# Latent attention: query tiles of 128 rows, rotation of four heads at once

**Profile.** The page is one execution under the profiler, slowest core; times in us unless marked ns, Lnnn a source line. Parts: engine busy times, 40 slices in busy tenths (PEclk is TensorE's granted clock), DMA queues, the critical chain, the costliest instruction groups (busy, mean ns, idle before and its releaser), DMA issues.

```text
span 1780.2 us, 21638 instructions
## 1 busy us (share of the span) xinstructions
PE 1735.8 (98%) x8291; PEld 1392.7 (78%) x8291; DVE 1027.0 (58%) x1433; ACT 696.6 (39%) x1122; POOL 85.5 (5%) x89
## 2 busy tenths in 40 slices
PE   7999999999999999988999999999999999999998
PEld 6778888688888888866657877888888887978776
DVE  5799453465555542476775534655554437366685
ACT  6222541543333322333653342533332213165564
POOL 1000000000000000033550000000000000000000
PEclk9999999999999999988999999999999998999999
DMA  6277334222222232210012212222223231320201
GB/s 200 72 247 226 114 123 145 69 94 96 94 94 94 94 102 93 84 58 16 25 48 99 96 42 71 95 94 94 94 94 112 83 112 59 108 77 24 72 25 47
DMA packets 155702, 164.20 MB, mean 92 GB/s; under 512 B 2966, under 2 KB 151887, under 8 KB 155375
## 3 DMA queue, kind: packets, MB, share of 16 engines
q1 hardware_dynamic: 155008, 162.51, 28.2%
q0 software_dynamic: 240, 0.53, 0.2%
q10 hardware_dynamic: 383, 0.19, 0.0%
HBM read 159.81 MB, written 3.15 MB: 92 GB/s over the span
## 4 chain that ended last, share of the span: by engine, by line
PE 92%; DVE 5%; ACT 1%; issue 1%; POOL 1%; DMA 0%; SPq 0%; DVEq 0%; ACTq 0%
PE bank L891 90%; PE bank L1279 1%; DVE w_lo L2032 1%; DMA x_nat<-in_x_dram 0%; ACT w_hi L1561 0%; DVE cv L2142 0%; PE bank L1519 0%; PE bank L954 0%; ACT mla_p_b L1561 0%; PE bank L1547 0%; DVE mla_k L2465 0%; DVE mla_k L2464 0%; POOL mla_q L868 0%; POOL sq L867 0%; POOL mla_q L869 0%
## 5 line engine op out<-in xcount | busy, mean ns | idle before, releaser
L891 PE MATMUL bank<-h_hi,w_hi 128*128 128x512 f32 (+1 forms) x1464 | 577.9, 395 | 6.7 <-DVE w_lo L2032 2.7
L891 PE MATMUL bank<-h_lo,w_hi 128*128 128x512 f32 (+1 forms) x1464 | 571.9, 391 | 0.0
L891 PE MATMUL bank<-h_hi,w_lo 128*128 128x512 f32 (+1 forms) x1464 | 571.8, 391 | 0.0
L2032 DVE TENSOR_TENSOR w_lo<-w_raw,w_hi 128x2048 fp32r<-128x2048 f32 (+3 forms) x142 | 290.1, 2045 | 294.8 <-ACT w_hi L1561 294.5
L1561 ACT ACTIVATE w_hi<-w_raw 128x2048 fp32r<-128x2048 f32 (+3 forms) x142 | 239.6, 1689 | 383.9 <-PE bank L891 378.4
L891 PEld LDWEIGHTS bank<-h_hi,w_hi 128*128 128x128 f32 (+1 forms) x1464 | 275.9, 188 | 71.6 <-issue 9.1
L891 PEld LDWEIGHTS bank<-h_hi,w_lo 128*128 128x128 f32 (+1 forms) x1464 | 275.8, 188 | 58.5
L891 PEld LDWEIGHTS bank<-h_lo,w_hi 128*128 128x128 f32 (+1 forms) x1464 | 275.9, 188 | 57.9 <-issue 1.4
L891 PE MATMUL bank<-g_hi,w_hi 128*128 128x512 f32 x352 | 136.9, 389 | 0.0
L891 PE MATMUL bank<-g_lo,w_hi 128*128 128x512 f32 x352 | 136.9, 389 | 0.0
L891 PE MATMUL bank<-g_hi,w_lo 128*128 128x512 f32 x352 | 136.9, 389 | 0.0
(11 more groups left out here) (356 smaller groups left out, 2142.4 us busy)
## 6 DMA issues: line engine op xcount, KB each, us to landing
w_raw<-in_ffn_w_up_dram SPq DMA_DIRECT2D x44, 1024.0 KB, 5.1
w_raw<-in_ffn_w_down_dram SPq DMA_DIRECT2D x16, 1024.0 KB, 5.1
w_raw<-in_w_in_dram SPq DMA_DIRECT2D x13, 1024.0 KB, 5.3
w_whole<-in_xa_wkv_dram SPq DMA_DIRECT2D x12, 1024.0 KB, 5.6
w_whole<-in_w_ada_dram SPq DMA_DIRECT2D x12, 1024.0 KB, 7.6
w_raw<-in_xa_wq_dram SPq DMA_DIRECT2D x8, 1024.0 KB, 5.2
w_raw<-in_xa_wo_dram SPq DMA_DIRECT2D x8, 1024.0 KB, 5.2
w_raw<-in_pc_w_in_dram SPq DMA_DIRECT2D x6, 1024.0 KB, 5.3
```

The lines of the kernel that those rows point to most:

```text
L891: return nc.tensor.matmul(o, w, v, start=start, stop=stop, **kw)
L2032: return tt(lo_, v, hi.bitcast(f32), SUB)
```

**Old kernel.**

| what | value |
|---|---|
| time, median of 3 runs | 1781.86 us (1780.68 to 1782.56) |
| time of the profiled execution | 1781.96 us, span 1780.2 us |
| TensorE busy | 1735.8 us, 98% of the span |
| VectorE busy | 1027.0 us, 58% |
| ScalarE busy | 696.6 us, 39% |
| GpSimd busy | 85.5 us, 5% |
| chain that ended last | TensorE 92%, VectorE 5%, ScalarE 1%, GpSimd 1% |

**Reference program.**

```python
def apply_rope(x, cos, sin):
    half = x.shape[-1] // 2
    c = cos.astype(x.dtype)
    s = sin.astype(x.dtype)
    x1, x2 = x[..., :half], x[..., half:]
    return jnp.concatenate([x1 * c - x2 * s, x1 * s + x2 * c], axis=-1)

def mla_attention(h, cos, sin, w_dq_dkv, q_norm_g, w_uq, kv_norm_g, w_ukv, w_o):
    b, t, _ = h.shape
    c = h @ w_dq_dkv
    cq, ckv, k_pe = jnp.split(c, [Q_LORA, Q_LORA + KV_LORA], axis=-1)
    q = (rmsnorm(cq, q_norm_g) @ w_uq).reshape(b, t, MLA_HEADS, QK_NOPE + QK_ROPE)
    q_nope = q[..., :QK_NOPE]
    q_pe = apply_rope(q[..., QK_NOPE:], cos[:, :, None, :], sin[:, :, None, :])
    kv = (rmsnorm(ckv, kv_norm_g) @ w_ukv).reshape(b, t, MLA_HEADS, QK_NOPE + V_HEAD)
    k_nope, v = kv[..., :QK_NOPE], kv[..., QK_NOPE:]
    k_pe = apply_rope(k_pe, cos, sin)
    nb = t // Q_BLOCK
    kpos = jnp.arange(t)

    def block(args):
        qn, qp, i = args
        s = (jnp.einsum("bqhd,bkhd->bhqk", qn, k_nope)
             + jnp.einsum("bqhr,bkr->bhqk", qp, k_pe)).astype(jnp.float32) * MLA_SCALE
        qpos = i * Q_BLOCK + jnp.arange(Q_BLOCK)
        s = jnp.where(kpos[None, :] <= qpos[:, None], s, NEG)
        p = jax.nn.softmax(s, axis=-1).astype(v.dtype)
        return jnp.einsum("bhqk,bkhd->bqhd", p, v)

    qn_b = q_nope.reshape(b, nb, Q_BLOCK, MLA_HEADS, QK_NOPE).transpose(1, 0, 2, 3, 4)
    qp_b = q_pe.reshape(b, nb, Q_BLOCK, MLA_HEADS, QK_ROPE).transpose(1, 0, 2, 3, 4)
    o = lax.map(block, (qn_b, qp_b, jnp.arange(nb)))
    o = o.transpose(1, 0, 2, 3, 4).reshape(b, t, MLA_HEADS * V_HEAD)
    return o @ w_o
```

**Change tried.** Weights of the queries are loaded in four slabs of four heads, and while they are split they are put in order: all plain columns, then all rotated columns. Three tiles of 128 rows serve four heads: A and B hold the plain rows of two heads each, C the rotated rows of all four. VectorE evicts C once, shuffles it once on 128 partitions, and GpSimd multiplies it by cosines and sines once for four heads; the sum of the two products is done by VectorE, per head, into the head's query. Rotation of a group of heads is issued a pair of heads before its first scores. Key, value and query tiles come in the order of MLA_TILES, so the second half of the key tiles lies between the first query tiles and the first scores. The latents' squares are made on ScalarE, each into its own buffer, and TensorE adds them up in its column sums; those of the key and value latent stand inside the last slab of the down-projection. Angles are made on 128 partitions instead of 32. Weights and transposes of the attention get other buffers. The diff is cut to its core:

```diff
-          ("down0", 12), ("dq", 3), ("ukv", 2), ("uq", 8), ("mla_o", 4), ("wq1", 4), ("wo1", 4), ("up1", 22),
+          ("down0", 12), ("dq", 3), ("ukv", 2), ("uq", 4), ("mla_o", 4), ("wq1", 4), ("wo1", 4), ("up1", 22),
...
+        q_turn, q_swap = sq
...
+        MLA_TILES = [(_kind, _i) for _kind, _r in (("K", range(4)), ("V", range(8)), ("A", range(1)), ("C", range(1)),
+                                                   ("K", range(4, 8)), ("B", range(1)), ("C", range(1, 2))) for _i in _r]
+        for _g in range(1, 4):
+            MLA_TILES += [("A", _g), ("B", _g)] + ([("C", _g + 1)] if _g < 3 else [])
+        MLA_BANK = {("A", 0): 4, ("C", 0): 5, ("K", 4): 0, ("K", 5): 6, ("K", 6): 7, ("K", 7): 0, ("B", 0): 4, ("C", 1): 5}
...
+        LATENT_SQ = {"ckv": [lk[:, 8, :], lk[:, 9, :]], "cq": [lk[:, 10, :], lk[:, 11, :], sq[1][:, :]]}
...
-            squares("ckv")
-            pool.wait_ge(squares_ready, POOLED.index("ckv") + 1)
+
             pool.wait_ge(q_base, 1)
+            pool.wait_ge(sin_done, 2)
             k_, t_ = kpe_raw[64:96, :], fb[0][64:96, :]
             link(nc.gpsimd.tensor_tensor(t_, t_, r_sin[64:96, :], MUL))
             link(nc.gpsimd.tensor_tensor(k_, k_, r_cos[64:96, :], MUL))
             nc.gpsimd.tensor_tensor(k_, k_, t_, ADD).then_inc(k_rotated, 1)
-            pool.wait_ge(k_rotated, 1)
-            squares("cq")
-
-            for h in range(MH):
-                pool.wait_ge(q_base, h + 2)
-                q = lq[64:96, h % 4, :]
-                link(nc.gpsimd.tensor_tensor(lsh[h % 2][64:96, :], lsh[h % 2][64:96, :], r_sin[64:96, :], MUL))
-                link(nc.gpsimd.tensor_tensor(q, q, r_cos[64:96, :], MUL))
-                nc.gpsimd.tensor_tensor(q, q, lsh[h % 2][64:96, :], ADD).then_inc(q_ready, 1)
-
-
+            for g in range(4):
+                pool.wait_ge(k_rotated, g + 1)
+                pool.wait_ge(q_base, g + 2)
+                link(nc.gpsimd.tensor_tensor(q_swap[:, :], q_swap[:, :], r_sin[:, :], MUL))
+                nc.gpsimd.tensor_tensor(q_turn[:, :], q_turn[:, :], r_cos[:, :], MUL).then_inc(k_rotated, 1)
...
+            for s, tiles in enumerate(([(0, 0, P), (1, P, P)], [(2, 0, P), (3, 64, 96)], [(4, 0, P), (5, P, P)])):
+                slab("dq", FIRST["dq"] + s, tiles, DT, 160 if s == 1 else 256, h_operand,
+                     ready=(split_lo, SPLIT0["mix1"]) if s == 0 else None,
+                     between=(lambda: stat_sum("mix1")) if s == 0 else (lambda: column_sums("ckv")) if s == 2 else lambda: None)
+            column_spread("ckv", 1)
...
+                c = P if kind == "B" else 0
+                nope, turn_ = ([v[:, 0:3 * 4 * NOPE].rearrange("p (k c) -> p k c", k=3) for v in (w_hi[pair_of(n)], w_lo[pair_of(n)])],
+                               [v[:, 3 * 4 * NOPE:3 * 4 * QKD].rearrange("p (k c) -> p k c", k=3) for v in (w_hi[pair_of(n)], w_lo[pair_of(n)])])
+                wh, wl = turn_ if kind == "C" else nope
+                slab_tile("uq", n, 0, o, 3, lambda k: (wh[:, k, c:c + P], wl[:, k, c:c + P]),
+                          lambda k: (cq_hi[:, k, :], cq_lo[:, k, :]), free=False,
+                          ready=(split_lo, SPLIT0["cq"]) if (kind, i) == ("A", 0) else None, **made)
+
+            for i in range(4):
+                pe.wait_ge(tile_free, TILE0["ukv"] - 3 + i)
+                mla_tile("K", i)
+                if i == 2:
+                    column_sums("cq")
+            for i in range(8):
+                pe.wait_ge(tile_free, mla_free("K", i) if i < 4 else mla_free("V", i - 4))
+                mla_tile("V", i)
+                if i == 3:
+                    column_spread("cq", 2)
+            mla_tile("A", 0)
+            mla_tile("C", 0)
+            pe.wait_ge(tile_free, mla_free("V", 6))
+            mla_tile("K", 4)
+            pe.wait_ge(latent_root, 2)
+            mla_tile("K", 5)
+            mla_tile("K", 6)
+            pe.wait_ge(tile_free, mla_free("K", 4))
+            mla_tile("K", 7)
...
-            query(0)
-            query(1)
-            pe.wait_ge(tile_free, TILE0["uq"])
-            pe.wait_ge(rope_ready, 1)
+            pe.wait_ge(tile_free, mla_free("V", 7))
             scores(0)
-            pe.wait_ge(latent_root, 2)
-            query(2)
+            pe.wait_ge(tile_free, mla_free("A", 0))
+            mla_tile("B", 0)
             scores(1)
-            query(3)
-            pe.wait_ge(tile_free, TILE0["uq"] + 3)
+            pe.wait_ge(tile_free, mla_free("C", 0))
+            mla_tile("C", 1)
             for pair in range(MH // 2):
-                first, second = 2 * pair, 2 * pair + 1
+                first, second, g = 2 * pair, 2 * pair + 1, (pair + 2) // 2
                 if pair + 1 < MH // 2:
                     scores(first + 2)
                 if pair:
                     values(pair - 1)
+                else:
+                    pe.wait_ge(tile_free, mla_free("C", 1))
                 turn(first)
-                if pair + 2 < MH // 2:
-                    query(first + 4)
+                if g < 4:
+                    kind = "B" if pair % 2 else "A"
+                    pe.wait_ge(tile_free, mla_free(kind, g) - 1)
+                    mla_tile(kind, g)
                 if pair + 1 < MH // 2:
                     scores(second + 2)
                 turn(second)
-                if pair + 2 < MH // 2:
-                    query(second + 4)
+                if pair % 2 and g < 3:
+                    pe.wait_ge(tile_free, mla_free("B", g))
+                    mla_tile("C", g + 1)
...
+            def latent_squares(name):
+                for i, o in enumerate(LATENT_SQ[name]):
+                    act.wait_ge(*norm_source(name, i))
+                    m = a(o, NORM_SRC[name][0](i), ACT.Square)
+                m.then_inc(squares_ready, 1)
+
+            latent_squares("ckv")
...
+            def small_root(name):
+                _, col, diagonals, _ = SMALL[name]
+                root(name)
+                for b in range(NB):
+                    ts(diagonals[:, b * P:(b + 1) * P], ident[:, :], col[:, b:b + 1], None, MUL).then_inc(diag_ready, 1)
...
+                    if s == 2 and j == 0:
+                        gain_low("ckv")
+                        small_root("ckv")
...
+            def query_pair(kind, g):
+
+                b, h = made(kind, g), 4 * g + 2 * (kind == "B")
+                wait(dve, ls_ready, 3 * (h - 2))
+                for j in range(2):
+                    r0 = j * NOPE
+                    m = stt(lq[0:NOPE, (h + j) % 4, :], b[r0:r0 + NOPE, :], MLA_SCALE, rstd[r0:r0 + NOPE, :], MUL, MUL)
+                m.then_inc(tile_free, 1)
+
+            def query_turn(g):
+                b = made("C", g)
+                wait(dve, q_ready, 4 * g)
+                stt(q_turn[:, :], b[:, :], MLA_SCALE, rstd[:, :], MUL, MUL).then_inc(tile_free, 1)
+                dve.wait_ge(tile_free, mla_free("C", g))
+                nc.vector.stream_shuffle(q_swap[:, :], q_turn[:, :], swap).then_inc(q_base, 1)
+
+            def query_sum(h):
+                dve.wait_ge(k_rotated, h // 4 + 2)
+                wait(dve, ls_ready, 3 * (h - 3))
+                v = slice(h % 4 * 32, h % 4 * 32 + 32)
+                tt(lq[rr, h % 4, :], q_turn[v, :], q_swap[v, :], ADD).then_inc(q_ready, 1)
+
+            dve.wait_ge(latent_root, 1)
+            for i in range(4):
+                keys(i)
+            split(FIRST["ukv"] + 1)
+            small_root("cq")
+            for i in range(8):
+                token_values(i)
+                if i == 1:
                     gain_low("cq")
-            split(FIRST["uq"] + 1)
-
-            def query(h):
-                dve.wait_ge(slab_half, 2 * FIRST["uq"] + h + 1)
-                wait(dve, ls_ready, 3 * (h - 3))
-                stt(lq[0:QKD, h % 4, :], q_bank(h)[0:QKD, :], MLA_SCALE, rstd[0:QKD, :], MUL, MUL).then_inc(tile_free, 1)
-                dve.wait_ge(tile_free, TILE0["uq"] + h + 1)
-                wait(dve, q_ready, h - 1)
-                nc.vector.stream_shuffle(lsh[h % 2][rr, :], lq[rr, h % 4, :], swap).then_inc(q_base, 1)
+                if i == 3:
+                    split(FIRST["uq"])
+            dve.wait_ge(latent_root, 2)
+            query_pair("A", 0)
+            query_turn(0)
+            keys(4)
+            keys(5)
+            query_sum(0)
+            query_sum(1)
...
-                if pair + 2 < MH // 2:
-                    query(first + 4)
+                if pair % 2 == 0 and g < 4:
+                    query_pair("A", g)
+                    query_sum(4 * g)
+                    query_sum(4 * g + 1)
+                elif g < 4:
+                    query_pair("B", g)
+                    query_sum(4 * g + 2)
+                    query_sum(4 * g + 3)
                 if pair + 1 < MH // 2:
                     sums(first + 2)
                     maxima(second + 2)
                 if pair < MH // 2:
                     turned(second)
```

(168 more changed lines are left out.)

82 lines of the change are left out of this document (30 added, 52 removed).

**Effect.** The kernel needs nearly the same time, 0.43% less.

The kernel after takes 1772.23 us (1769.47 to 1775.98) against 1781.86 us (1776.99 to 1782.56). The ratio is 0.9957, 95% interval 0.9944 to 0.997: some 7.7 us faster (5.3 to 10.0; the two medians lie 9.6 us apart), and not the 25 us that were forecast. The profiled execution took 1775.77 us, 6.2 us less than that of before; it is one of the longer of its kernel, 3.5 us above the median.

The account below looks back on a forecast made before the run. TensorE was taken to set the pace mid-attention and to wait at both ends. Gains of 10 us in front, 10 in the loop and 4 to 5 at the end, together 25 us, gave 1757 us, range 1746 to 1769.

Parts of the forecast that it names:

- Front, forecast 10 us: Front of latent attention: earlier squares on ScalarE and rotation behind key tiles close most idle time, lift the clock: 10 us.
- 36 matmuls at 0.43 us, 15 us: Nearly all inside the loop over heads: 12 query tiles replace 16, saving 36 matmuls of 0.43 us, 15 us of TensorE.
- 10 of these 15 us kept in the loop: Loop over heads: VectorE ends close to TensorE's new time, so 10 of TensorE's 15 us are counted as gain.
- 20% of slack on VectorE: Loop over heads: VectorE has some 20% of slack, so with its added work it ends close to TensorE's new time.
- the new sum of VectorE's query work, 27.4 us: Latent attention: VectorE loses 22.4 us of evictions and shuffles, gains about 27.4 us of copies, evictions, shuffles and sums.
- End, forecast 4 to 5 us: End of latent attention: last heads' rotation no longer precedes the scores, 4 to 5 us; ScalarE's softmax still delays TensorE.
- The way to the other side: Loop: three engines wait for each other every pair, clock near 0.77, savings given back at some 1788 us; slower: 0.05.

**Why the prediction was right in direction and wrong in size.**

The change makes the kernel some 7.7 us faster because the front of the latent attention, up to the loop over pairs of heads, lost most of its holes: in the profiled execution TensorE waited 3.7 instead of 10.4 us there, ran at the full clock, and started the loop 13.2 us sooner. The 25 us that were forecast were missed because that loop, in which all 36 saved matmuls lie, got no shorter. In the profiled execution it took 112.33 instead of 104.60 us: all of VectorE's query work of a pair now stands ahead of the softmax's reciprocal and maxima, TensorE waits 2.2 us for the exponentials behind four of the pairs, and behind three of these waits its clock fell to half. How often the clock falls there differs between executions: with the same loop code, and only the column sums and the root of the key and value latent moved in the front, the loop took 105.63 us. So the loop got 1 to 8 us longer where a gain of 10 us was forecast. With the reciprocal alone moved ahead of the query work the kernel took 1766.33 instead of 1772.23 us, and the loop 102.94 us.

- **Front, forecast 10 us: right in kind, 3 us too small.** The loop starts 13.2 us sooner. With the last four key tiles put back ahead of the first query tiles, so that the rotation is exposed again, the kernel took 1778.55 us; with the column sums and the root of the key and value latent put back behind the key tiles, 1778.45 us. Both parts are needed, each for about 6 us of time by the medians.
- **36 matmuls at 0.43 us, 15 us: the first step that failed.** The 0.43 us is the duration of a matmul, and matmuls overlap: starts in the trace are 0.23 us apart, and a tile of nine takes 2.16 us with 96 rows (874.27 to 876.43 us before) as with 128. Four tiles fewer are 4 x 2.16 = 8.6 us. The Trainium skill, "Perfetto Trace Analysis", Identifying the Most-Contended Engine, says that the busy share of matmuls is not a good measure of how close a kernel is to roofline, because they are pipelined and look smaller in the trace; this trace shows the overlap, but a matmul's record, 0.39 us, is longer than the 0.23 us between starts, not smaller. The Trainium skill, "TensorE: Matmul & The Clock Gate", Back-to-back issue gap, gives an isolated gap of N / 2.4 + 2.5 ns at the full clock; an estimate by that page is 216 ns for 512 columns, and the trace's 0.23 us is near it. The same section of the Trainium skill gives about 131 ns for 512 columns in a sustained stream of weight loads and matmuls; the 0.23 us of this trace does not reach that.
- **10 of these 15 us kept in the loop: the step that failed most.** The forecast weighed busy shares, 20% of slack on VectorE, and the new sum of VectorE's query work, 27.4 us, was right: 27.5 us. But the place of the work counted, not its sum. Before, 0.69 + 0.72 us of query work stood ahead of the reciprocal, and a second query tile gave TensorE 2.16 us of work meanwhile, in each of pairs 0 to 5. Now 2 x 0.69 + 2 x 0.68 us stand there, and in every second pair (and in pair 5) there is one tile only. TensorE waits 2.2 us there, four times, and in three of the four the 28 matmuls behind took 8.3 to 8.4 instead of 5.1 us, at a granted clock of 0.50 (1.2 GHz) for most of them instead of 1.00.
- **The sum of the loop in the profiled execution.** 8.6 us less work; waits of TensorE between the two moments of 11.0 instead of 5.1 us, 5.9 more; runs at the lower clock: three of 28 matmuls at 3.3 us extra against one before, 6.5 more, and 3.3 us at the loop's start (9.12 us from its first scores, at 829.28, to the next ones, at 838.40 us; before 5.81 us, 842.46 to 848.27 us), together 9.8 more. -8.6 + 5.9 + 9.8 = +7.1 of the measured +7.7 us. In the execution whose loop took 105.63 us the waits, 12.2 instead of 5.1 us, alone ate 7.2 of the 8.6 us.
- **End, forecast 4 to 5 us: wrong.** The last wait for GpSimd's rotation, 1.62 us, is gone, but in its place TensorE waits 2.18 us for the exponentials, and the 28 matmuls behind take 8.32 us as they took 8.46 us before.
- **The way to the other side** was named (three nearly even engines wait for each other, and the clock falls) and happened behind four of the pairs, not in all; the front's gain outweighed it.

That the holes cost through the clock too is shown by two runs beside the windows. Making one query tile a second time in three of the pairs, 27 matmuls more and nothing else, brought 1768.49 us: the extra 2.07 us filled the hole and the 28 matmuls behind it took 5.10 us. Cutting the sums on VectorE to 64 of 512 columns brought 1763.55 us, 8.7 us for 5.5 us of shorter sums. Why the clock falls behind one such wait and not behind another stays open, and what the best order of this loop would be was not tried.

**What to carry to other kernels.**

Price a matmul by the distance between starts in the timeline, not by its mean duration. Before work is taken from a full engine, look at what its queue does while another chain runs: the work that is taken away may have been what covered that chain, and on TensorE a hole of 2.2 us cost 3.3 us more behind it, at the lower clock, in three of four cases. On an engine with slack, put the short step that another engine waits for (here a reciprocal of 0.18 us) ahead of the long ones that have time. Where the clock can fall, read a stage in more than one execution before its length is put down to the code.

**What was not expected of the hardware.**

- Waits of the same length were followed by the full clock and by half of it. These are the waits of TensorE in the loop, ahead of the same 28 matmuls, over the seven traces; the matmuls took 5.0 to 5.1 us at the full clock and 8.3 us or more where it was 0.50 for most of them:

| wait, us | waits | 28 matmuls in 5.0 to 5.1 us | in 6.7 us | in 8.3 us or more |
|---|---|---|---|---|
| 0.85 to 1.25 | 5 | 5 | | |
| 1.62 (kernel before) | 1 | | | 1 |
| 1.78 and 1.79 | 2 | 1 | | 1 |
| 1.99 to 2.05 | 3 | | | 3 |
| 2.17 and 2.18 | 10 | 4 | 1 | 5 |
| 2.91 | 1 | | | 1 |

- The clock also fell with no hole in sight. In the run with the reciprocal moved ahead it was 0.54 from 794 to 797 us, with nine matmuls in that time, though TensorE had been busy all the while since its last wait, 0.88 us, ended at 785.18 us. In the kernel after it was 1.00 in the same 3 us, with 15 matmuls. The record does not show why.
- More work made the kernel faster: 27 matmuls more, 3.7 us less.
